# Ten weight slots rounded in the first tile without a store, and rounded and stored in the second

### What does this kernel compute?

```python
# x: (4, 8192, 1024) float32; output the same
h = rms_norm(x, norm1_g)
proj = h @ w_in                         # u_a | v_a | x_b | g_a | g_b, 4608 columns
y_a = gmlp_mixer(u_a, v_a, ...)         # gelu, layer norm of v, W_s over blocks of 128 frames
y_b = s5_mixer(x_b, ...)                # diagonal state space, gelu, GLU with w_glu
merged = sigmoid(g_a) * (y_a @ w_branch_a) + sigmoid(g_b) * (y_b @ w_branch_b)
x = x + merged @ w_out
h2 = rms_norm(x, norm2_g)
x = x + (silu(h2 @ w_ffn_gate) * (h2 @ w_ffn_up)) @ w_ffn_down      # hidden 2816
return rms_norm(x, norm_f_g)
```

### What does the change do?

Ten slots (`LATE`: the six up slots, the second halves of `mA` and `wo`, and two down slots of the second half) are rounded into the ring in tile 0 and not stored; in tile 1 they are rounded from `w_f` once more and stored then, and tiles 2 to 7 load them from `w_d`. The two down slots among them were converted from HBM to HBM before, with a load in tile 0. Loads of tile 2 now wait for the store too. In tile 0 SyncE's down loads of the first half stand among the stores of the last gate slots. GpSimd's casts of the second gate and up slots stand ahead of the LayerNorm steps `v_rstd`, all of them or the last.

```diff
--- before.py
+++ after.py
@@ -37,6 +37,7 @@
 
 
 
+LATE = tuple(("u", fc) for fc in range(6)) + (("mA", 1), ("wo", 1), ("d", 1, 1), ("d", 1, 2))
 R_AFTER = (3, 7, 11, 15)
 Y_AFTER = (9, 13, 17, 21)
 
@@ -490,9 +491,21 @@
 
         return SLOT_NO[key[0:1] + key[2:]]
 
+    def what_of(key):
+        return key[0:1] + key[2:]
+
+    def kept_in(what):
+
+        return 1 if what in LATE else 0
+
     def converted(key):
 
-        return key[1] == 0 and key[0] != "d"
+        what = what_of(key)
+        return key[1] == 0 and (what[0] != "d" or what in LATE) or key[1] == 1 and what in LATE
+
+    def kept_from(key):
+
+        return converted(key) and key[1] == kept_in(what_of(key))
 
     def refill(engine, key):
 
@@ -502,7 +515,7 @@
             s_free, v_free = used_by[n - NRING]
             engine.wait_ge(s_free, v_free)
             last = key_of[n - NRING]
-            if converted(last):
+            if kept_from(last):
                 engine.wait_ge(C[weight(last)], 16)
 
     key_of = {n: key for key, n in load_no.items()}
@@ -626,14 +639,14 @@
             key = (what[0], tt) + what[1:]
             s = SLOT_NO[what]
             refill(sync, key)
-            if tt < 2:
+            if tt < 3:
                 sync.wait_ge(C[s], 16)
             size = SLOTS[s][1]
             sync.dma_start(out=slot(key)[:, 0:size], in_=w_d[s, :, 0:size]).then_inc(landed[key][0], 16)
 
         def keep(*what):
 
-            key = (what[0], 0) + what[1:]
+            key = (what[0], kept_in(what)) + what[1:]
             s = SLOT_NO[what]
             sync.wait_ge(*landed[key])
             size = SLOTS[s][1]
@@ -677,9 +690,15 @@
             if tt < LAST:
                 for b in range(4):
                     load_x(tt + 1, b)
-            take = load if tt else (lambda _, *what: keep(*what))
+            def take(tt, *what):
+                if tt > 1 or tt == 1 and what not in LATE:
+                    load(tt, *what)
+                elif tt == kept_in(what) and what[0] != "u":
+                    keep(*what)
+
             for half in range(2):
-                take(tt, "mA", half)
+                if tt != 1 or half == 0:
+                    take(tt, "mA", half)
                 take(tt, "mB", half)
             if tt < LAST:
                 sync.wait_ge(E_f, 24 * tt + 24)
@@ -694,15 +713,26 @@
             else:
                 take(tt, "wo", 0)
                 load(tt + 1, "wB")
-            take(tt, "wo", 1)
+            if tt == 1:
+                keep("mA", 1)
+            else:
+                take(tt, "wo", 1)
             if tt < LAST:
                 for h in range(2):
                     load(tt + 1, "v", h)
+            if tt == 1:
+                keep("wo", 1)
             if tt == 0:
                 chunks_out(sync, NTILES + 1, XT_own(1))
                 chunks_in(NTILES + 1, U_own(1))
             for fc in range(6):
+                if tt == 0 and fc == 5:
+                    load(tt, "d", 0, 1)
                 take(tt, "g", fc)
+                if tt == 1 and fc:
+                    keep("u", fc - 1)
+                if tt == 0 and fc >= 4:
+                    load(tt, "d", 0, 2 * (fc - 4))
                 if fc == 1 and 0 < tt < LAST:
                     chunks_in(NTILES + tt + 1, U_own(tt + 1))
                 take(tt, "u", fc)
@@ -712,7 +742,14 @@
                 for i in range(3):
                     if (h, i) == (1, 2) and tt < LAST:
                         chunks_back(tt + 1)
-                    load(tt, "d", h, i)
+                    if (h, i) == (0, 0) and tt == 1:
+                        load(tt, "d", h, i)
+                        keep("u", 5)
+                    elif ("d", h, i) in LATE and tt < 2:
+                        if tt:
+                            keep("d", h, i)
+                    elif h or tt:
+                        load(tt, "d", h, i)
             if tt < LAST:
                 load(tt + 1, "glu")
         for b in range(4):
@@ -761,10 +798,10 @@
             g.wait_ge(V_vs, 3 * i + 3)
             rsqrt(rs_v[:, b:b + 1], ms_v[:, b:b + 1]).then_inc(P_v, 1)
 
-        def cast(*keys):
+        def cast(tt, *keys):
 
             for what in keys:
-                key = (what[0], 0) + what[1:]
+                key = (what[0], tt) + what[1:]
                 s = SLOT_NO[what]
                 refill(g, key)
                 size = SLOTS[s][1]
@@ -783,7 +820,7 @@
                 g.tensor_scalar(out=hb[:, b, :], in0=xb2[:, i % 2, b, :], scalar1=rs_n[:, b:b + 1], scalar2=None,
                                 op0=ALU.mult).then_inc(P_hb, 1)
             if i == 1:
-                cast(("f", 1))
+                cast(0, ("f", 1))
             if 2 <= i <= 5:
                 convert((("d", 0, 0), ("d", 0, 1), ("d", 0, 2), ("d", 1, 0))[i - 2])
             if i == 5:
@@ -795,16 +832,16 @@
 
                 g.wait_ge(E_kt, 8)
                 g.wait_ge(A_O, 1)
-                cast(("wB",), ("v", 0), ("v", 1))
+                cast(0, ("wB",), ("v", 0), ("v", 1))
 
         for b in range(4):
             norm(n_norm1(0, b))
         g.wait_ge(E_x, 4 * NTILES)
-        cast(("f", 0), ("f", 2))
+        cast(0, ("f", 0), ("f", 2))
         for b in range(4):
             v_rstd(0, b)
-        cast(("f", 3), ("f", 4), ("f", 5), ("glu",))
-        cast(("mA", 0), ("mB", 0), ("mA", 1), ("mB", 1), ("wo", 0))
+        cast(0, ("f", 3), ("f", 4), ("f", 5), ("glu",))
+        cast(0, ("mA", 0), ("mB", 0), ("mA", 1), ("mB", 1), ("wo", 0))
         for tt in range(NTILES + 1):
             if tt:
                 for b in range(4):
@@ -814,21 +851,30 @@
                     rsqrt(rs_f[:, b:b + 1], ms_f[:, b:b + 1]).then_inc(P_f, 1)
             if tt == NTILES:
                 break
+            if tt == 1:
+                cast(1, ("mA", 1))
             if tt < LAST:
                 for b in range(4):
                     norm(n_norm1(tt + 1, b))
-            if tt == 0:
-                cast(("wo", 1))
+            if tt < 2:
+                cast(tt, ("wo", 1))
             for b in range(4):
                 norm(n_norm2(tt, b))
             if tt == 0:
-                cast(("g", 0), ("u", 0))
+                cast(0, ("g", 0), ("u", 0), ("g", 1))
+            elif tt == 1:
+                cast(1, ("u", 0))
             if tt < LAST:
                 for b in range(4):
+                    if tt < 2 and b == 3:
+                        cast(tt, ("u", 1))
                     v_rstd(tt + 1, b)
             if tt == 0:
-                cast(*[(k, fc) for fc in range(1, 6) for k in "gu"])
-                convert(("d", 1, 1), ("d", 1, 2))
+                cast(0, *[(k, fc) for fc in range(2, 6) for k in "gu"])
+                cast(0, ("d", 1, 1), ("d", 1, 2))
+            elif tt == 1:
+                cast(1, *[("u", fc) for fc in range(2, 6)])
+                cast(1, ("d", 1, 1), ("d", 1, 2))
 
 
     def pe_program(pe):
```

### What did one profiled run look like?

How to read it: one execution, slowest core, us unless ns; L and a number is a source line. 1 busy time by engine, 2 the same in 40 slices (tenths; PEclk the granted TensorE clock), 3 DMA queues, 4 the chain that set the end, 5 groups by cost and what they waited for, 6 DMA issues and landing times.

```text
span 2123.6 us, 33381 instructions; the slowest of 8 cores (2106.7 to 2123.6 us)
## 1 busy us (share of the span) xinstructions
PE 1936.4 (91%) x10756; PEld 924.5 (44%) x10756; DVE 1128.3 (53%) x2064; ACT 642.9 (30%) x1103; POOL 250.3 (12%) x389
## 2 busy tenths in 40 slices
PE   3597676967999999999999999999999999999897
PEld 1364333423444444444444444444444444444443
DVE  7866785344164725573556546552647173825322
ACT  6664222411134214321433232413242234213210
POOL 6652001100011001000110001000010011000001
PEclk9879797988999999999999999999999999999999
DMA  8969669699674356635664465445744565264332
GB/s 226 204 155 218 182 149 223 193 207 205 216 235 165 133 185 210 211 121 186 219 195 153 150 219 179 176 146 192 238 142 146 198 214 192 102 210 166 140 133 96
DMA packets 123222, 383.88 MB, mean 181 GB/s; under 512 B 42672, under 2 KB 67632, under 8 KB 91696
## 3 DMA queue, kind: packets, MB, share of 16 engines
q1 hardware_dynamic: 108656, 343.47, 48.2%
q0 software_dynamic: 5040, 33.56, 10.6%
q10 hardware_dynamic: 9360, 4.72, 0.8%
HBM read 351.57 MB, written 62.13 MB: 195 GB/s over the span
## 4 chain that ended last, share of the span: by engine, by line
PE 78%; DMA 11%; DVE 4%; issue 3%; ACT 3%; POOL 1%; SPq 0%; DVEq 0%; POOLq 0%; ACTq 0%
PE ps L939 14%; PE ps L1103 14%; PE ps L1086 13%; PE ps L1079 12%; PE ps L1059 5%; PE ps L1039 5%; DMA arena<-w_f 4%; DMA xt_d<-arena 4%; PE ps L868 3%; PE ps L876 3%; PE ps L1046 2%; PE ps L929 1%; DMA arena<-norm_g 1%; DMA arena<-w_d 1%; PE ps L853 1%
## 5 line engine op out<-in xcount | busy, mean ns | idle before, releaser
L1086 PE MATMUL ps<-arena 128*128 128x512 bf16 x1408 | 338.2, 384 | 16.2 <-DMA arena<-w_f 16.2
L939 PE MATMUL ps<-arena 128*128 128x512 bf16 x1536 | 345.1, 383 | 8.6 <-DVE arena L1613 8.2
L1079 PE MATMUL ps<-arena 128*128 128x512 bf16 x1408 | 338.0, 383 | 8.1 <-DMA arena<-w_f 6.6
L1103 PE MATMUL ps<-arena 128*128 128x512 bf16 x1408 | 306.6, 380 | 10.7 <-DMA arena<-w_d 10.7
L747 POOL TENSOR_TENSOR arena<-arena 128x1 f32<-128x1 f32 x160 | 53.2, 332 | 1655.7 <-ACT arena L1123 1462.9
L1354 ACT ACTIVATE arena<-ps 128x512 f32<-128x512 f32 x176 | 104.4, 597 | 425.4 <-PE ps L1079 399.3
L1123 ACT ACTIVATE arena<-arena 128x1024 bf16<-128x1024 f32 x160 | 168.8, 1055 | 211.8 <-DVE arena L1750 125.6
L939 PEld LDWEIGHTS ps<-arena 128*128 128x128 bf16 x1536 | 149.8, 99 | 189.3 <-issue 21.0
L1086 PEld LDWEIGHTS ps<-arena 128*128 128x128 bf16 x1408 | 138.7, 99 | 187.3 <-issue 24.8
L1813 DVE TENSOR_TENSOR arena<-arena,ps 128x512 bf16<-128x512 f32 x176 | 119.7, 686 | 183.0 <-PE ps L1086 180.7
L1103 PEld LDWEIGHTS ps<-arena 128*128 128x128 bf16 x1408 | 137.6, 98 | 176.3 <-issue 12.7
(11 more groups left out here) (148 smaller groups left out, 2032.1 us busy)
## 6 DMA issues: line engine op xcount, KB each, us to landing
arena<-w_d SPq DMA_DIRECT2D x193, 1024.0 KB, 6.1
arena<-w_f POOLq DMA_DIRECT2D x24, 1024.0 KB, 15.2
w_d<-arena SPq DMA_DIRECT2D x23, 1024.0 KB, 13.8
arena<-w_d SPq DMA_DIRECT2D x35, 512.0 KB, 4.5
arena<-x_prev SPq DMA_DIRECT2D x32, 512.0 KB, 10.0
arena<-x_own SPq DMA_DIRECT2D x32, 512.0 KB, 7.5
out<-arena SPq DMA_DIRECT2D x32, 512.0 KB, 2.9
arena<-w_d SPq DMA_DIRECT2D x16, 768.0 KB, 6.8
```

The source lines that it names most:

```text
L939: t = pe.matmul(bank(key), w[:, k, i * 128:(i + 1) * 128], hTa[:, k, :], start=(k == 0), stop=(k == 7))
L1079: t = pe.matmul(bank(key), w[:, k, ff * 128:(ff + 1) * 128], hTb[:, k, :], start=(k == 0), stop=(k == 7))
L1086: t = pe.matmul(bank(key), w[:, k, ff * 128:(ff + 1) * 128], hTb[:, k, :], start=(k == 0), stop=(k == 7))
L1103: t = pe.matmul(bank(("d", tt, h, b)), act[:, f, b * 128:(b + 1) * 128], w[:, fi, :], start=(f == 0), stop=(f == NF - 1))
```

### What were the times without the change?

| | us |
|---|---|
| median of two timed runs | 2126.05 (2121.64 to 2130.46) |
| the profiled execution's own time | 2125.62 |
| its span, slowest core | 2123.6 |
| TensorE matmuls busy | 1936.4 (91%) |
| VectorE busy | 1128.3 (53%) |
| ScalarE busy | 642.9 (30%) |
| GpSimd busy | 250.3 (12%) |

### What happened to the run time?

Change in run time: -1.4%.

The changed kernel takes 2092.61 us (median of 11 runs) against 2128.32 us for the kernel before (10 runs): a ratio of 0.9861, with a 95% interval of 0.9826 to 0.9896. By the ratio that is 2128.32 x (1 - 0.9861) = 29.6 us less (22 to 37 by the interval). The profiled execution took 2100.34 us with a span of 2098.8 us.

A forecast was written before the change was run, and what follows sets the result against it. TensorE was taken to bound the kernel behind the first FFN, with full DMA engines delaying weights in the first tile. A gain of 36 us less 7 in the second tile, net 29, gave 2098 us, 8 in 10 between 2084 and 2117.

The forecast's parts named there:

- The first tile gains 36 us: First tile, branch mix to FFN end: of 48 us lost there, 12 us would stay, a gain of 36 us.
- 48 us of the first tile were its own: Branch mix to FFN end took 223.5 us in the first tile, 175.6 in the second; the 48 us between were the first's.
- The split into 35 us of waits and 13 of clock: First tile's 48 us: 35 us TensorE waits for rounded slots, the other 13 a granted clock of 0.73 to 0.93.
- 7.5 MB of stores and 1.75 MB of down reloads are 27 us of DMA time: First tile: dropped stores free 22 us and dropped down reloads 5 us of all sixteen DMA engines.
- the price: DMA time per MB by the queues' shares: 3.0 us for a plain MB, 6.7 us through the rounding queue.
- The down wait goes since the loads no longer stand behind the up stores: First tile: TensorE's 10.7 us wait for the first down slot should go, as down loads no longer follow up-slot stores.
- The second gate slot ahead of the LayerNorm steps takes most of 6.6 us: First tile: issuing the second gate slot before the LayerNorm waits should remove most of a 6.6 us TensorE wait.
- The second tile loses 7 us to late slots: Second tile: second out slot and first two up slots, issued 10 to 20 us before use, add 7 us waits and clock.
- The landing time that was taken: Second tile: a rounded slot was taken to land in 15.5 us (median), against issue 10 to 20 us before use.

### Why was the prediction right, and what it mis-sized?

The prediction was 2098 us, between 2084 and 2117; measured were 2092.61 us against 2128.32 (ratio 0.9861, 0.9826 to 0.9896). Its net, 36 us gained in the first tile less 7 lost in the second, is 29 us; the ratio gives 29.6. That they agree so closely is luck, as the interval runs from 22 to 37 us and two of the terms were off, by 3 and by 7 us.

**Main cause.** The first tile of the kernel before ran with full DMA engines (share 1.0 from 440 to 540 us), and TensorE waited there for rounded weights. Taking bytes out of that stretch lets them land in time: the first tile, from branch mix to the end of down, fell from 221.9 to 189.0 us on the median core, and all of that lies between the first gate matmul and the last down one. Medians over eight cores of one profiled execution each, in us; those of the two parts need not add up to that of the whole:

```
                                              first tile   up to gate   gate to down
kernel before                                      221.9         62.1          159.7
kernel before, new order of issue alone            208.6         61.8          146.5
changed, with the old order of issue               197.1         62.3          132.9
changed, stores' bytes as spare transfers          202.2         62.2          140.3
  the same in its first run                        204.3         62.3          135.5
changed, same bytes out of held ring buffers       202.0         62.5          137.0
changed, two down slots converted as before        193.6         67.7          126.5
changed kernel                                     189.0         62.3          125.8
```

With the ten slots treated as in the change but the old order of issue, 24.8 of the 32.9 us are there. With the eight stores' bytes put back as transfers that nobody waits for, 13.2 us are lost again (gate to down: 9.7 and 14.5 in two runs). With the same bytes stored out of the ring buffers, which stay held meanwhile, it is 13.0 (gate to down 11.2), so holding adds nothing that these runs can tell. Taken one after another, the new order brings 221.9 to 208.6, the two down slots rounded straight into the ring 208.6 to 202.0, and the eight stores left out 202.0 to 189.0: 13.3, 6.6 and 13.0 us. The 6.6 us of the two down slots hold only beside the stores: with the stores already gone, converting the two from HBM to HBM again cost 0.7 us between the first gate matmul and the last down one, less than two runs of one kernel differ. The other 4 us of that run's 193.6 come from a granted clock of 0.77 to 0.80 on half of its cores in the part ahead, where no instruction was changed. No run tells whether a byte costs its time in the DMA engines or in the memory behind them.

**The first tile gains 36 us: right, 33 measured.** The step said that 48 us of the first tile were its own and that 12 would stay. Its excess over the 175.6 us of a tile without waits is now 189.0 - 175.6 = 13.4 us. The waits that remain for up slots are 2.0 to 8.5 us a core, after 10.1 to 16.6 before. The split into 35 us of waits and 13 of clock fits too: from the first gate matmul to the last down one the slowest core's matmuls went from 128.0 us at a granted clock of 0.89 to 120.3 us at 0.97, and its waits fell by 27 us.

**7.5 MB of stores and 1.75 MB of down reloads are 27 us of DMA time: mis-sized as a gain.** That is the engines' time. In the 10^6 bytes in which the price was read the stores are 7.9 MB, and putting these bytes back cost TensorE 13.2 us by the whole tile and 10 to 15 from the first gate matmul on: 1.2 to 1.8 us a MB and not 3.0. Why not all of it comes back as waiting isn't shown; the engines do have room in parts of the tile (share 0.32 from 380 to 400 us on the slowest core of the changed kernel). The gain still came out, as it was taken as 48 less 12 us, and the 12 weren't worked out from these prices.

**The down wait goes since the loads no longer stand behind the up stores: right, for half of the reason.** Before, that wait was 9.4 to 15.2 us on the cores, and it is 0 in the changed kernel. With only the loads moved ahead and everything stored, 2.7 to 9.0 us of it stayed: on one core the second down load was issued 0.2 us after its buffer came free and took 21.7 us to land. With the up stores gone and the loads left where they were, it was 0 on all cores. The queue's order mattered, but so did the bytes that ran beside the load.

**The second gate slot ahead of the LayerNorm steps takes most of 6.6 us: right.** With the old order in the changed kernel gate matmuls waited 4.9 to 7.7 us on seven of eight cores; in the changed kernel on none. The order as a whole was worth 8.1 us on top of the slots (197.1 to 189.0; 7.1 from the first gate matmul on) and 13.3 us on the kernel before (221.9 to 208.6).

**The second tile loses 7 us to late slots: the size was off.** From the end of the first tile's down to the end of the second's, the median core went from 222.5 to 222.6 us. The slowest lost 4.6, with a wait of 2.7 us for the second up slot and a granted clock of 0.95 in the stretch around it; one core lost 1.3 and the others 0.4 at most. The landing time that was taken, 15.5 us, is the median over all rounding transfers of the kernel before. In its first tile it was 26.0 us on the slowest core (with the two HBM to HBM conversions), in the changed kernel's first tile 16.6, and in the changed kernel's second tile 10.5 (5.7 to 13.5). The slot that was waited for took 12.7 us to land, and TensorE was ready for it 10 us after its issue. The DMA share rose from 0.40 to 0.66 in the longest stretch, and the highest of any 20 us of the second tile from branch mix on was 0.89.

The two errors, 7 us in the second tile and 3 us the other way in the first, leave 4 us on the median core (32.7 us gained for 29 forecast). They don't show in the time of the slowest core, since that depends on the spread between cores as well: the slowest core of the profiled run came to the first tile 13 us after the median one, so its span fell by 24.8 us where the median core's fell by 32.7.

Transfers on SyncE's queue slow those on GpSimd's, without any wait between them: with the spare transfers the waits for up slots rose from 2.0 to 8.5 us a core to 10.9 to 15.3. The Trainium skill says in "DMA: Bandwidth & Descriptors", section "Queues, rings and completion order", that each DMA engine serves its queues in turn, a packet at a time; by that rule a store takes its share from a rounding transfer whichever queue it stands in, and the runs agree with that, though no trace here shows the turns themselves.

### What carries over to other kernels?

Where DMA engines are full in one stage and half idle in the next, work that needn't be done in the first (here keeping a rounded copy) can be done once more and later: 9.7 MB more went through the dearer rounding queue and the kernel still gained 1.4%. Price a byte by the stage in which it moves: here 1.2 to 1.8 us a MB in the full stage, near nothing where the share was 0.4 to 0.9. Take landing times from the stage in question too: in the changed kernel rounded slots took 16.6 us in the first tile and 10.5 us in the second (medians on one core). And before a small difference is given to a cause, look whether it lies in the part of the kernel that the edit touches: 4 of 4.6 us in one run didn't.

### What did the runs show of the hardware that I had not expected?

- A buffer of a five-deep ring that is held until its store is done cost no more than the same bytes alone (202.0 against 202.2 us in the first tile; 137.0 against 140.3 and 135.5 from the first gate matmul to the last down one).
- The granted clock can be lower with no wait in sight: from branch mix to the first gate matmul of the first tile one core was busy for all of 70.7 us at 0.80, and another core of the same execution took 62.3 us for the same matmuls at 0.95. What lowered it isn't shown.
- A small transfer can be the victim. The state space's 0.5 MB transfer through HBM was waited for by nobody before the change. With the new order alone it held TensorE up on four cores, for 1.7 to 9.0 us, and with 6.7 us more for an out slot the worst core's first tile took 221.9 us where the median was 208.6. In the changed kernel one core of eight waited 6.8 us for it; with the spare transfers five did, for up to 9.0 us.
- The DMA engines can be as full as before (share 1.02 from 460 to 480 us in both kernels) while the slowest core's TensorE goes from 17.4 to 19.1 busy us of 20: the share tells that there is a limit, not who pays for it.
